# Block 0 of a two-layer decoder step on eight cores: another order of loads, weight splits and products

## The diff under test

In block 0 the parameters, the x tiles and the weight quarters all go on the sync queue, in another order, and the small transfers are issued by GpSimd after x tile 3. VectorE makes the low parts of the first ten quarters, GpSimd the later ones. The first two weight tiles are multiplied tile by tile for each k; the bias row's product comes behind all of them, and the spread of the norm one quarter earlier. On VectorE the parameter arithmetic moves ahead of the x tiles and the polynomial behind the diagonals. The load of the residual x waits for six output chunks. The queries' 16 tiles are split in key/value chunks 3 to 5 instead of 3 to 7. The diff, cut:

```diff
--- before.py
+++ after.py
@@ -60,10 +60,11 @@
 CHUNKS = C_O2 + KT
 PPR = 4
 OPEN = 3
-XQ_TILES = [range(0), range(0), range(0), range(0, 4), *[range(n, n + 3) for n in range(4, KT, 3)]]
+XQ_TILES = [range(0), range(0), range(0), range(0, 4), range(4, 10), range(10, KT), range(0), range(0)]
 X1_GROUPS = [slice(0, 1), slice(1, 2), *[slice(n, n + 2) for n in range(2, KT, 2)]]
 SCALE_KV = [range(0), range(0), range(0), range(0, 3), range(3, 5), range(5, 6), range(6, 7), range(7, 8)]
-W_AT_X = {0: 0, 1: 1, 3: 2, 5: 3, 7: 4, 9: 5, 11: 6, 13: 7}
+W_AT_X = {0: 1, 2: 2, 3: 3, 6: 4, 7: 5, 10: 6, 11: 7, 14: 8, 15: 9}
+LOW_DVE = 10
 RESULT = [slice(0, 5), slice(5, 10), slice(10, 14), slice(14, KT)]
 Y_PARTS = (slice(0, KT // 2), slice(KT // 2, KT - 2))
 PASSES = ((0, 0), (0, 1), (1, 0))
@@ -305,7 +306,8 @@
     @block.sync
     def _(sp):
         def load_quarter(n):
-            sp.wait_ge(S["w_split"], n - RAWQ + 1)
+            if n >= RAWQ:
+                sp.wait_ge(S["w_split"], n - RAWQ + 1)
             sp.dma_start(raw[:, n % RAWQ, :], quarter(n)).then_inc(RAW[n % RAWQ], 16)
 
         def load_chunk(c):
@@ -313,10 +315,11 @@
                 sp.wait_ge(S["c_lo"], c - RING + 1)
             sp.dma_start(wraw[:, c % RING], t["w_b"][c]).then_inc(WRAW[c % RING], 16)
 
-        n = RAWQ
+        sp.dma_start(prm[:], t["prm"]).then_inc(S["par_in"], 16)
+        n = 0
         for k in range(KT):
             sp.dma_start(xland[:, k, :], t["x_t"][:, k, :]).then_inc(X_IN[k], 16)
-            if k % 2 and k >= KT // 2 - 1:
+            if k in (0, 1, 3, 6, 8, 10, 12, 14):
                 load_quarter(n)
                 n += 1
         for n in range(n, BLOCKS * BQ):
@@ -341,6 +344,12 @@
     def _(pool):
         pool.memset(ones[:], 1.0).then_inc(S["ones_ready"], 1)
         pool.memset(eps[:], EPS).then_inc(S["eps_ready"], 1)
+        pool.wait_ge(X_IN[3], 16)
+        pool.dma_start(ohx, t["onehot"]).then_inc(S["tab_in"], 16)
+        pool.dma_start(tab[0:NBUCKET, :], t["table"]).then_inc(S["tab_in"], 16)
+        pool.dma_start(ident[:], t["ident"]).then_inc(S["const_in"], 16)
+        for dst, src in ((keep, "keep"), (halo, "halo"), (nsk, "sinks"), (nsks, "sinks_s")):
+            pool.dma_start(dst[:], t[src]).then_inc(S["mask_in"], 16)
 
         def flat(ap):
             return ap.rearrange("p k c -> p (k c)")
@@ -351,7 +360,8 @@
             pool.wait_ge(S["c_hi"], c)
             pool.tensor_scalar(flat(wsp[:, c % RING, 0]), flat(wraw[:, c % RING]), 1.0, 1.0, ALU.mult, ALU.mult).then_inc(S["c_hi"], 1)
 
-        for n in range(BLOCKS * BQ):
+        pool.wait_ge(S["w_split"], LOW_DVE)
+        for n in range(LOW_DVE, BLOCKS * BQ):
             hi, lo = quarter_parts(n)
             pool.wait_ge(S["w_hi"], n + 1)
             pool.tensor_tensor(lo, raw[:, n % RAWQ, :], hi.bitcast(F32), ALU.subtract).then_inc(S["w_split"], 1)
@@ -366,6 +376,7 @@
             high(n)
         pool.wait_ge(S["y_ready"], 2 * BLOCKS)
         pool.wait_ge(S["stage_lo"], 3)
+        pool.wait_ge(S["c_used"], 6)
         pool.dma_start(x1[:], t["x_t"][:, :, T0:NT]).then_inc(S["xres_in"], 16)
         pool.wait_ge(S["x1_lo"], KT)
         pool.wait_ge(S["x1_sq"], KT)
@@ -452,8 +463,6 @@
             j = x[2]
             pe.wait_ge(S["w_split"], AT[x] + 1)
             for k in range(j * QK, j * QK + QK):
-                if x[:2] == (0, 0):
-                    pe.wait_ge(S["x_lo"], k + 1)
                 for n, (wp, xp) in enumerate(PASSES):
                     for g, c in enumerate(cols):
                         op = pe.matmul(ps[:, bank + g, 0:c.stop - c.start], qsp[:, RANK[x] % NQ, wp, k % QK, :], (xh, xl)[xp][:, k, c],
@@ -465,7 +474,25 @@
                 if x[0] > 1 and x[1] == 0 and 5 <= k <= 10:
                     gates(x[0] - 1, (k - 5) // 2, (k - 5) % 2)
 
-        for segment in SEGMENTS:
+        def first_products():
+
+            for j in range(NQ):
+                pe.wait_ge(S["w_split"], AT[0, 1, j] + 1)
+                for k in range(j * QK, j * QK + QK):
+                    pe.wait_ge(S["x_lo"], k + 1)
+                    for tile in range(2):
+                        for n, (wp, xp) in enumerate(PASSES):
+                            for g in range(GROUPS):
+                                op = pe.matmul(ps[:, 3 * tile + g, 0:TG], qsp[:, RANK[0, tile, j] % NQ, wp, k % QK, :],
+                                               (xh, xl)[xp][:, k, grp(g)], start=(k == 0 and n == 0), stop=(k == KT - 1 and n == 2))
+                        if k % QK == QK - 1:
+                            op.then_inc(S["w_used"], 1)
+            pe.wait_ge(S["tab_ready"], 1)
+            pe.matmul(ps[0:NH, RB_, 0:BW], tab, ohx, start=True, stop=True).then_inc(S["bias_mm"], 1)
+            token_squares()
+
+        first_products()
+        for segment in SEGMENTS[1:]:
             for x in segment:
                 i, tile, j = x
                 if tile < 2:
@@ -480,12 +507,7 @@
                     elif j == 0:
                         pe.wait_ge(S["u_read"], 2 * i + tile - 1)
                     quarter_products(x, GATE_BANK[i][tile - 2], [slice(T0, NT)])
-                if x == (0, 1, NQ - 2):
-                    pe.wait_ge(S["tab_ready"], 1)
-                    pe.matmul(ps[0:NH, RB_, 0:BW], tab, ohx, start=True, stop=True).then_inc(S["bias_mm"], 1)
-                if x == (0, 1, NQ - 1):
-                    token_squares()
-                if x == (0, 2, NQ - 1):
+                if x == (0, 2, 2):
                     spread_rms()
 
         def chunk(c, k):
@@ -652,9 +674,6 @@
     @block.scalar
     def _(act):
         own = Chain(act, S["act_step"])
-        act.dma_start(prm[:], t["prm"]).then_inc(S["par_in"], 16)
-        for n in range(RAWQ):
-            act.dma_start(raw[:, n, :], quarter(n)).then_inc(RAW[n], 16)
 
         act.wait_ge(S["root_in"], 1)
         act.activation(spt[:, 1, :], spt[:, 0, :], ACT.Exp, scale=-1.0).then_inc(S["root_done"], 1)
@@ -681,19 +700,12 @@
         for k in range(KT):
             act.wait_ge(X_IN[k], 16)
             act.activation(xh[:, k, :], xland[:, k, :], ACT.Copy, scale=prm[:, k, R_GPRE:R_GPRE + 1]).then_inc(S["x_hi"], 1)
-            if k in W_AT_X:
-                high_quarters(W_AT_X[k])
             if k >= 6:
                 act.wait_ge(S["x_added"], k - 4)
             act.activation(xsq[k], xland[:, k, :], ACT.Square).then_inc(S["x_sq"], 1)
-            if k == 3:
-                act.dma_start(ohx, t["onehot"]).then_inc(S["tab_in"], 16)
-                act.dma_start(tab[0:NBUCKET, :], t["table"]).then_inc(S["tab_in"], 16)
-                act.dma_start(ident[:], t["ident"]).then_inc(S["const_in"], 16)
-                for dst, src in ((keep, "keep"), (halo, "halo"), (nsk, "sinks"), (nsks, "sinks_s")):
-                    act.dma_start(dst[:], t[src]).then_inc(S["mask_in"], 16)
-
-        high_quarters(9)
+            if k in W_AT_X:
+                high_quarters(W_AT_X[k])
+
         act.wait_ge(S["bias_sb"], 1)
         act.dma_start(bias_row[:, :], brow).then_inc(S["bias_out"], 16)
         act.wait_ge(S["const_in"], 16)
@@ -949,6 +961,17 @@
     def _(dve):
         own = Chain(dve, S["dve_step"])
 
+        split = 0
+
+        def low_quarters(rank):
+
+            nonlocal split
+            for n in range(split, rank + 1):
+                hi, lo = quarter_parts(n)
+                dve.wait_ge(S["w_hi"], n + 1)
+                dve.tensor_tensor(lo, raw[:, n % RAWQ, :], hi.bitcast(F32), ALU.subtract).then_inc(S["w_split"], 1)
+            split = rank + 1
+
         def mean_eps(out, in_):
             return dve.tensor_scalar(out, in_, 1.0 / D, EPS, ALU.mult, ALU.add)
 
@@ -956,6 +979,13 @@
         lam = prm[:, :, R_LAM]
         own.link(dve.tensor_scalar(spt[:, 2, :], lam, -1.0, None, ALU.mult))
         dve.tensor_tensor(spt[:, 0, :], lam, spt[:, 2, :], ALU.max).then_inc(S["root_in"], 1)
+        own.step(dve.tensor_scalar(hbr[:], prm[:, :, R_BR], 0.5, None, ALU.mult))
+        own.step(dve.tensor_scalar(hbi[:], prm[:, :, R_BI], 0.5, None, ALU.mult))
...
+        own.step(dve.tensor_copy(oc[:, :, 3:5], prm[:, :, R_SC + 1:R_SC + 3]))
 
         def x_tile(k):
 
@@ -965,6 +995,8 @@
 
         for k in range(KT):
             x_tile(k)
+            if k in W_AT_X:
+                low_quarters(W_AT_X[k])
             if k:
                 if k > 1:
                     dve.wait_ge(S["x_added"], k - 1)
...
-        own.link(dve.tensor_scalar(sp2[:], s2_, 1.0 / 17.0, None, ALU.mult))
-        for n in (15, 13, 11, 9, 7, 5, 3):
-            own.link(dve.scalar_tensor_tensor(out=sp2[:], in0=sp2[:], scalar=1.0 / n, in1=s2_, op0=ALU.add, op1=ALU.mult))
...
@@ -1013,6 +1029,12 @@
         for n in range(ROWS):
             w = P if n < ROWS - 1 else NT - SEQ
             dve.tensor_scalar(dg[0:w, n, 0:w], ident[0:w, 0:w], sxs[0:w, n:n + 1], None, ALU.mult).then_inc(S["diag"], 1)
+        own.link(dve.tensor_scalar(sp2[:], s2_, 1.0 / 17.0, None, ALU.mult))
```

(18 more changed lines are left out.)

## The computation

```python
def rglru_layer(x, conv_prev, h0, g_pre, g_post, w_in, conv_w, conv_b, w_r, b_r, w_i, b_i, lam, w_out):
    xn = rmsnorm(x, g_pre)
    u, gate = jnp.split(xn @ w_in, 2, axis=-1)
    ...   # causal convolution over u, gates r and i from conv @ w_r, conv @ w_i, softplus(-lam)
    _, h = lax.associative_scan(lru_combine, (a, bterm), axis=1)
    y = h.astype(x.dtype) * jax.nn.silu(gate)
    out = y @ w_out
    return x + rmsnorm(out, g_post), new_conv, h[:, -1]

def trunk(...):
    x, c, h = rglru_layer(...)
    k, v = shared_kv(x, g_kv, w_kv)          # rmsnorm(x) @ w_kv
    x = swa_layer(x, k, v, ...)              # rmsnorm(x) @ w_qg, attention with sinks and bias, @ w_out
```

## The kernel as it stood

| what | value |
|---|---|
| median of 2 runs | 999.42 us (999.31 to 999.53) |
| profiled execution, its own time | 999.34 us |
| span of its slowest core | 997.5 us (cores 983.8 to 997.5) |
| PE busy | 939.3 us (94%) |
| DVE busy | 649.2 us (65%) |
| ACT busy | 508.9 us (51%) |
| POOL busy | 310.6 us (31%) |

### One profiled run, no edit

One profiled execution on the slowest core, in us unless ns is written; L12 is line 12 of the kernel. 1 busy time (PEld: TensorE's weight loads), 2 busy tenths in 40 slices (PEclk: granted clock), 3 DMA queues, 4 the chain that ended last, 5 costly groups with the idle time before them and its releaser, 6 DMA issues.

```text
span 997.5 us, 16020 instructions; the slowest of 8 cores (983.8 to 997.5 us)
## 1 busy us (share of the span) xinstructions
PE 939.3 (94%) x6576; PEld 914.1 (92%) x6576; DVE 649.2 (65%) x939; ACT 508.9 (51%) x797; POOL 310.6 (31%) x200
## 2 busy tenths in 40 slices
PE   3999999999999999999999979797998999999995
PEld 3999999999999999999999869797998888889995
DVE  4978294672852944736718796365885877878694
ACT  5923725536337245254362553354654765756571
POOL 1336183452452532624524440000102252433000
PEclk9999999999999999999999989899998999999998
DMA  9613033233232332312312467984279656465471
GB/s 252 209 52 113 22 95 105 77 95 106 68 104 73 95 96 75 107 53 64 100 60 75 136 224 121 218 298 170 66 266 259 219 206 253 170 213 209 169 256 43
DMA packets 44406, 139.44 MB, mean 140 GB/s; under 512 B 4835, under 2 KB 12332, under 8 KB 34988
## 3 DMA queue, kind: packets, MB, share of 16 engines
q1 hardware_dynamic: 33552, 123.33, 38.3%
q0 software_dynamic: 1840, 6.85, 3.8%
q10 hardware_dynamic: 8940, 8.23, 2.6%
HBM read 134.82 MB, written 7.76 MB: 143 GB/s over the span
## 4 chain that ended last, share of the span: by engine, by line
PE 83%; DVE 8%; DMA 5%; ACT 2%; issue 2%; POOL 0%; SPq 0%; ACTq 0%; DVEq 0%
PE ps L459 41%; PE ps L500 19%; PE ps L493 10%; PE ps L446 8%; DMA raw<-in_w_a 3%; DMA wraw<-in_w_b 2%; PE ps L585 2%; DVE wsp L1163 1%; PE ps L604 1%; DVE cv L971 1%; DVE xl L963 1%; PE ps L595 1%; ACT wsp L734 1%; DVE h L1072 1%; DVE h L1143 0%
## 5 line engine op out<-in xcount | busy, mean ns | idle before, releaser
L459 PE MATMUL ps<-xh,qsp 128*128 128x342 f32 (+1 forms) x2048 | 386.3, 312 | 18.4 <-DVE xl L963 16.9
L459 PEld LDWEIGHTS ps<-xh,qsp 128*128 128x128 f32 x2048 | 331.3, 190 | 20.1 <-issue 14.7
L357 POOL TENSOR_TENSOR qsp<-raw,qsp 128x512 fp32r<-128x512 f32 x128 | 210.0, 1648 | 320.9 <-ACT qsp L677 319.5
L459 PE MATMUL ps<-xl,qsp 128*128 128x342 f32 (+1 forms) x1024 | 235.6, 311 | 0.0
L1163 DVE TENSOR_TENSOR wsp<-wraw,wsp 128x2048 fp32r<-128x2048 f32 x72 | 165.8, 2305 | 61.1 <-ACT wsp L734 60.7
L734 ACT ACTIVATE wsp<-wraw 128x2048 fp32r<-128x2048 f32 x70 | 133.8, 1913 | 111.4 <-PE ps L500 64.2
L459 PEld LDWEIGHTS ps<-xl,qsp 128*128 128x128 f32 x1024 | 178.2, 190 | 0.0
L677 ACT ACTIVATE qsp<-raw 128x512 fp32r<-128x512 f32 x128 | 78.3, 625 | 190.6 <-PE ps L459 150.6
L493 PE MATMUL ps<-yh,wsp 128*128 128x258 f32 x768 | 147.6, 293 | 16.6 <-DVE wsp L1163 9.8
L493 PEld LDWEIGHTS ps<-yh,wsp 128*128 128x128 f32 x768 | 125.5, 199 | 17.9 <-DVE wsp L1163 10.5
L500 PE MATMUL ps<-xq,wsp 128*128 128x260 f32 x1024 | 133.8, 289 | 5.7 <-DVE xq L1232 5.7
(11 more groups left out here) (190 smaller groups left out, 868.7 us busy)
## 6 DMA issues: line engine op xcount, KB each, us to landing
wraw<-in_w_b SPq DMA_DIRECT2D x72, 1024.0 KB, 6.1
raw<-in_w_a SPq DMA_DIRECT2D x125, 256.0 KB, 3.0
xland<-in_x_t SPq DMA_DIRECT2D x16, 513.0 KB, 16.0
raw<-in_w_ri SPq DMA_DIRECT2D x16, 256.0 KB, 2.6
bias_blk<-bias_row ACTq DMA_DIRECT2D x8, 512.0 KB
biasb<-bias_blk POOLq DMA_DIRECT2D x4, 1024.0 KB, 9.1
x<-in_x_t POOLq DMA_DIRECT2D x1, 2064.0 KB, 38.0
y_t<-gs ACTq DMA_DIRECT2D x14, 129.0 KB, 3.3
```

Of the source, the lines that this page charges most:

```text
L357: pool.tensor_tensor(lo, raw[:, n % RAWQ, :], hi.bitcast(F32), ALU.subtract).then_inc(S["w_split"], 1)
L459: op = pe.matmul(ps[:, bank + g, 0:c.stop - c.start], qsp[:, RANK[x] % NQ, wp, k % QK, :], (xh, xl)[xp][:, k, c], start=(k == 0 and n == 0 ...
```

## Expected

The prediction took TensorE to bound the kernel and summed 999.4 - 7.5 (block 0) - 4 (output chunks) - 4 (queries) = 984 us, with 974 to 993 us as the range.

## On the chip

New time over old: 0.9878, so faster.

The changed kernel takes 987.66 us (median of 11 runs, 985.23 to 989.68) where the kernel before takes 999.42: the ratio is 0.9878, with a 95% interval of 0.9857 to 0.9899. That is 12 us or 1.2% less, inside the forecast range and short of a gain of 2%. In some executions of any of these kernels the cores of one die run at a lower granted clock and take some per cent longer; those are left out of every comparison here. The profiled execution took 986.2 us; its slowest core, core 4, spans 984.4 us.

What follows compares the result with a forecast made beforehand.

Steps and rivals of the forecast that it cites:

- Block 0: 7.5 us net: Block 0: first products start near 12 and end near 58.5 us, gaining 9 us; 1.5 us given back, net 7.5 us.
- its way to a slower kernel: Block 0's quarters reach ScalarE late, gaining nothing; x1 load delays first norm 6 us; queries keep 4 us: 1001 us.
- I give back 1.5 us: After block 0's first products: late bias product delays the square root's table load, polynomial precedes rstd copy; 1.5 us lost.
- Residual load: 4 us: Output chunks: TensorE waits 9.8 us for VectorE's low weights; starting the x1 load six chunks in spares about 4 us.
- Queries: 4 us: Before the queries: TensorE waits 5.7 us for xq's last low tiles; splitting them two chunks earlier spares about 4 us.

## Review

### Why the forecast total held while block 0's share was wrong

The main cause of the measured gain is the later start of the residual load, the 2 MB of x that GpSimd loads beside the stream of weight chunks. Alone it took the kernel to a ratio of 0.9908, 9 us; splitting the queries' tiles earlier took it alone to 0.9947, 5 us; the whole block 0 part alone gave 0.9989, with 1 inside its interval. The two late edits together, without block 0, gave 0.9887, 11 us, which is all of the gain within the noise. Alone they come to 14 us; what is lost between them is not settled.

**"Block 0: 7.5 us net." Wrong: nothing.** This is the step that failed, and it failed at both ends.

- The forecast had the first two tiles' products start near 12 us and end near 58.5 us, because it took all of the 7.4 us that they had lost for waits for VectorE's low parts of x, which a steadier feed would remove. On the core it read, such waits were 2.8 us (1.28 and 1.54); the bias row's product among them and the wait ahead of it took 1.65, and 2.6 went with the slow start told below. The products start at 12.8 us (before: 13.6) and end, by the token squares behind them, at 63.6 us (before: 65.7), in the mean over the cores. On core 4 the first 72 of the 288 products take 16.0 us (12.98 to 28.96), the other 216 take 34.23, the forecast's 160 ns each. At 160 ns the 72 would take 11.5, so 4.5 us are lost. The first 21 run at about half pace in either kernel, three in 1.22 us where six take 1.10 later on, which costs some 2.6 us and was never a wait. The other 1.8 us are one wait, which stands in the same place on all 8 cores with 0.5 to 3.6 us: quarter 3 (the fourth quarter tile of weights that is loaded), queued behind the x tile of index 6, kept ScalarE idle for 5.3 us ahead of the x tile of index 4, which TensorE then waited for. The forecast named that delay for quarter 5 and as its way to a slower kernel; it struck quarter 3 and is part of the normal case.
- "I give back 1.5 us" was too little. From the token squares (the one-column products that sum the squares of x) to the first recurrent-gate product the kernel before takes 32.9 us, the changed one 34.8, and the block 0 part alone 36.0. The place is the one that was named, VectorE's work ahead of the copy of the norm (rstd), but it was priced without GpSimd: the nine diagonals take 4.11 us instead of 2.86 beside a busy GpSimd, and an operation of the polynomial that overlaps a subtraction of GpSimd takes 1.1 to 1.3 us instead of 0.18. With no such overlap a core of the changed kernel takes 33.2 us for the stretch, with one 34.1, with two 35.1 to 35.3. TensorE waits up to 1.9 us for rstd where it waited 1.4.
- Not foreseen, and shown: TensorE's granted clock falls to 0.50 for about 3 us on all 8 cores, with the bias product and the one-column products of the squares now directly behind each other. In a pair of kernels that differ only in the bias product's place, next to the squares or 18 products ahead of them, it fell there on 6 of 8 cores and on none. The 36 gate products behind it take 5.86 us instead of 4.37. That this costs the kernel time is not shown: rstd waited for VectorE on every core, and the core with 33.2 us had the fall too.
- Moving the polynomial behind the copy of rstd took the wait for rstd away but put it ahead of VectorE's evacuations: the stretch grew to 37.6 us. With the bias product moved forward as well it took 35.3 us. There TensorE waited 2.5 us for GpSimd's low parts, at the end of a chain through the evacuations and ScalarE's tanh and casts, and on six of eight cores its clock fell to 0.50 behind that wait instead (35.5 to 35.7 us on these, 34.1 on the other two). The bias product moved forward alone was not tried. What would carry an earlier block 0 through to the end is not settled here.

**"Residual load: 4 us." Right in kind, too small.** The forecast was that TensorE loses four fewer of its 9.8 us of waits for split weights; the edit alone brought 9 us. In the changed kernel the stage from the first output chunk to the norm shortened by 6.5 us in the mean over the cores and by 13.6 us on the core that was slowest before (109.0 to 95.4 us). The waits cost more than their own length: in two windows of 10 us TensorE's granted clock was 0.83. The reason given, contention, is only half of it. With the later load alone the transfer on the same core took 39.8 us against 38.0 and ScalarE still starved for 9.9 us at a stretch, but nearly three split chunks lay ready and TensorE stayed busy. What changed is when the contention comes. That it also gets milder is possible (34.0 us for the load in the mean over the cores before, 26.3 in the changed kernel), but was not separated.

**"Queries: 4 us." Right, slightly small.** The wait of 5.7 us ahead of the first query product went on every core, and the edit alone brought 5 us. The wait had cost more than its length: behind it the granted clock of the kernel before is at 0.50 for 4.2 to 5.5 us. On two of eight cores about 4 us came back within the queries, with a chunk that landed late; in the changed kernel these were the two slowest cores.

**The sum.** Block 0 was forecast about 7 us too high, and the two late edits, 11 us together, about 3 us too low; so 984 us was forecast and 987.66 measured. That the total lies within 4 us of the forecast is partly luck: two errors worked against each other.

The half pace of the first products agrees with the Trainium skill, page "TensorE: Matmul & The Clock Gate", Part 1, which has an idle TensorE begin at the lower of its two clock levels; but this trace's granted clock reads 1.00 from 8 to 16 us, so here only the durations bear it out. By the same section the clock is set by how busy TensorE has been recently. The trace shows the fall behind the squares, as 0.50, but it has TensorE busy for all of the 6.00 us before; whether this fall is a case of that stays open.

### What to carry to other kernels

Start a large side load when the main stream has filled its ring, not when the stage begins: on one core a transfer as slow as before (39.8 us against 38.0) then cost TensorE nothing. Before counting a gap between busy time and stretch as waits, price the first dozens of matmuls by their own rows, and follow a gain to the next point that all paths share: here 2 to 3 us were won by 64 us and gone by 98. Small VectorE operations ahead of something that TensorE waits for should be priced with GpSimd's work beside them: here the same eleven took 2.3 us or 4.4. And before blaming a clock that has fallen, look at which engine the next wait is for: here it was VectorE.

### What the runs showed of the hardware

- Two short runs of small products next to each other (0.83 us of the bias product, with 33 x 32 weights, then 2.06 us of one-column products) were followed by a granted clock of 0.50 for about 3 us, on 20 of 24 cores in three kernels, though TensorE was busy without a gap. The one-column run alone, set behind full products, was so on none of 40 cores in five kernels.
- Some 30 us with the DMA engines at a share of 0.95 to 1.01 moved 96 to 180 GB/s while the residual load, issued by GpSimd, ran beside the chunks; the same engines at the same share moved 306 to 347 GB/s shortly behind it. A full DMA share says nothing about bytes.
- VectorE's nine small diagonals took 4.11 us while GpSimd was busy, against 2.86 us in the kernel before. A 128x16 operation of VectorE that takes 0.18 us took 1.28 us beside a subtraction of GpSimd and ended 0.03 us after it.
